# Attention of the first two layers: projections with the tokens in the partitions, and value sums with the values stationary

## What was changed

Queries, keys and values now all come with the tokens in the partitions, in four groups of four units. A group's units hold pieces of up to four of the old units (`load_group`), its moving operand has 512 weight columns, and its two halves of the tokens fill two banks. ScalarE squares, VectorE multiplies by the gains, sums the squares per head, rotates the first 16 features and scales the keys; ScalarE copies the queries out, and TensorE turns the tiles. The exponentials are divided by their sums before they are turned, and the value sums run with the values stationary, straight into the layout that the next step wants.

```diff
+GROUP_UNITS = ((4, 5, 4), (5, 1, 4), (10, 1, 4), (15, 2, 2))
+GROUP_TILES = (3, 4, 4)
...
+            def load_group(at, u, s):
...
+                first, step, n = GROUP_UNITS[u // RING - 1]
+                part = u % RING
+                lo = part * D // RING
...
+                unit = t["units"][at + first:at + first + step * (n - 1) + 1:step, :, lo:lo + D // n].rearrange("u p c -> p u c")
+                sp.dma_start(raw[s][:, :].rearrange("p (u c) -> p u c", u=n), unit).then_inc(raw_full[s], d.inc(raw_full[s]))
...
                 for r in range(2):
-                    last = act.activation(a1("sc", (2 * (p % 2) + h) * 512 + r * T, T), bank(h, r * T, T), ACT.Exp,
+                    last = act.activation(bank(h, r * T, T), bank(h, r * T, T), ACT.Exp,
...
+                high(4)
+                spread_gains()
+                for g in range(3):
+                    squares(g)
+                    high(2)
+                    roots(g)
+                    if g:
+                        at = GROUP_AT[g - 1]
+                        turned_tiles(0, at, 2)
+                        turned_tiles(1, at + 2, GROUP_TILES[g - 1] - 2)
                     high()
...
+                    queries(g)
+                    high()
...
-            def attend(p, h):
+            def attend(p):
                 v0, step = PIECES[p][2:4]
-                for r in range(2):
-                    for kc in range(2):
+                for kc in range(2):
+                    for h in range(2):
                         av = A1["v"] + kc * VT * P + v0 + h * step
-                        last = pe.matmul(bank(3, r * P + h * HD, HD), a1("pts", h * 512 + kc * T + r * P, P), arena[:, av:av + HD],
+                        last = pe.matmul(bank(3, T, T)[h * HD:(h + 1) * HD, :], arena[:, av:av + HD], a1("pts", h * 512 + kc * T, T),
                                          start=(kc == 0), stop=(kc == 1))
...
-            def turn_outputs():
-                pe.wait_ge(on_ready, d.next(on_ready))
-                for r in range(2):
-                    last = pe.transpose(bank(3, T + r * P, P), rows_of_y[:, r * P:(r + 1) * P], ident)
...
+                def group_unit(g, part):
+                    s = unit()
+                    if part == 0:
+                        free = slot_free if g < 2 else act_free
+                        pe.wait_ge(free, d.next(free, 2))
+                        next_slot(), next_slot()
                     for half in range(2):
+                        for c in range(2):
+                            at = 2 * part + c, half * P, P
+                            n = GROUP_UNITS[g][2]
+                            hi, lo = (w[s].rearrange("p (u c x) -> p c u x", u=n, c=2)[:, c] for w in (w_hi, w_lo))
+                            last = mm3(group_bank(g, half).rearrange("p (u x) -> p u x", u=n), part_of(h_hi, *at), part_of(h_lo, *at), hi, lo,
+                                       part == 0 and c == 0, part == 3 and c == 1)
...
+                def turn_tiles(g, tiles, b):
+                    for k, j in enumerate(tiles):
+                        for half in range(2):
+                            last = pe.transpose(bank(b, k * T + half * P, P), group_tokens(g, half, j * P, P), ident)
...
-                for j in range(QKT):
-                    linear_unit(h_hi, h_lo, free=None if 4 <= j < 8 else slot_free)
...
-                        beside_tile(j - 1)
-                value_part(0)
-                statistic(QKT - 1).then_inc(stat_ready, d.inc(stat_ready))
...
-                spread()
-                value_part(0)
-                value_part(1)
...
-                scores(0)
-                value_unit()
+                for k in range(6):
+                    last = pe.matmul(bank(2, k * HD, HD), prm[:, P1["qk_g"] + 2 * k:P1["qk_g"] + 2 * k + 1].to_broadcast([P, P]), ident[:, 0:HD],
+                                     start=True, stop=True)
...
+                for g in range(4):
+                    for part in range(4):
+                        group_unit(g, part)
...
+                        if g >= 2 and part == 0:
+                            if g == 3:
+                                pe.wait_ge(qk_ready, d.next(qk_ready, 2))
+                            turn_tiles(g - 2, (0, 1), 0)
+                            turn_tiles(g - 2, range(2, GROUP_TILES[g - 2]), 1)
+                        if g == 3 and part == 2:
+                            pe.wait_ge(qk_ready, d.next(qk_ready, 2))
+                            scores(0)
...
                     turn_scores(p, 1)
+                    if more:
+                        scores(p + 1)
+                    fill()
...
-                    attend(p, 0)
-                    if more:
-                        scores(p + 1)
+                    pe.wait_ge(pts_ready, d.next(pts_ready))
+                    attend(p)
                     fill()
-                    pe.wait_ge(pts_ready, d.next(pts_ready))
-                    attend(p, 1)
-                    fill()
-                    turn_outputs()
...
+            def weights(p, h):
...
+                dve.tensor_tensor(a1("sc", (2 * (p % 2) + h) * 512, 512).rearrange("p (r k) -> p r k", r=2), bank(h).rearrange("p (r k) -> p r k", r=2),
+                                  small[:, c + 4:c + 6].to_broadcast([P, 2, T]), ALU.mult).then_inc(sc_ready, d.inc(sc_ready))
...
+                for g in range(3):
+                    gained(g)
+                    conv_taps(2)
+                    dve.wait_ge(qsd_ready, d.next(qsd_ready))
+                    dve.reciprocal(head_factors(rstd, g), head_factors(rows, g)).then_inc(vec, d.inc(vec))
+                    rope(g)
+                    keys(g)
+                    conv_taps(3)
```

More of the change, by code:

```diff
@@ L31 @@
 HD = 64
+ROPE = 16
 NG1 = 4
@@ L36 @@
 FF1 = 2816 // P
-TAPS_BESIDE = (2, 3, 3, 3, 1, 1, 1, 1, 1, 1, 1)
-K_TILES = ((2, 3), (6, 7), (10,))
+GROUP_UNITS = ((4, 5, 4), (5, 1, 4), (10, 1, 4), (15, 2, 2))
+GROUP_TILES = (3, 4, 4)
+GROUP_KEYS = ((2, 1), (1, 2), (0, 2))
+GROUP_ROPE = ((1, 2), (3, 1), (0, 4))
+GROUP_AT = (0, 3, 7)
+TILE_AT = {0: 0, 5: 1, 10: 2, 1: 3, 2: 4, 3: 5, 4: 6, 6: 7, 7: 8, 8: 9, 9: 10}
 LAG = 3
@@ L200, in ck, with group_bank, group_squares, group_tokens @@
             return arena[0:parts, A1["consts"] + K1[name] + lo:A1["consts"] + K1[name] + lo + n]
+        def group_bank(g, half):
+            return bank(4 + 2 * (g % 2) + half)
+        def group_squares(g):
+            heads = 2 * GROUP_TILES[g]
+            return a1("gates", 16 * T, 1024).rearrange("p (r h d) -> p r h d", r=2, d=HD)[:, :, 0:heads]
+        def group_tokens(g, half, lo, n):
+            return a1("gates", 20 * T + g % 2 * 1024 + half * 512 + lo, n)
+        def head_factors(buf, g):
+            return buf[:, 0:4 * QKT].rearrange("p (r h) -> p r h", r=2)[:, :, 2 * GROUP_AT[g]:2 * (GROUP_AT[g] + GROUP_TILES[g])]
+        def gain_rows(at, n=1):
+            return ck("hsel", at * P, n * P)
+        def angle_rows(k):
+            return ck("hstat", k * ROPE, ROPE)
         def bank(b, lo=0, n=512):
@@ L303, in _ @@
                 sp.dma_start(raw[s][:, :], t["units"][s]).then_inc(raw_full[s], d.inc(raw_full[s]))
+            def load_group(at, u, s):
+                sp.wait_ge(hi_ready, d.next(hi_ready))
+                sp.wait_ge(lo_ready, d.next(lo_ready))
+                first, step, n = GROUP_UNITS[u // RING - 1]
+                part = u % RING
+                lo = part * D // RING
+                if n == 2:
+                    first, lo = first + part // 2, part % 2 * D // 2
+                unit = t["units"][at + first:at + first + step * (n - 1) + 1:step, :, lo:lo + D // n].rearrange("u p c -> p u c")
+                sp.dma_start(raw[s][:, :].rearrange("p (u c) -> p u c", u=n), unit).then_inc(raw_full[s], d.inc(raw_full[s]))
             def load(index, s):
@@ L320, in _ @@
                 for u in range(done, len(order)):
-                    load(at + order[u], (layer * UNITS1 + u) % RING)
+                    s = (layer * UNITS1 + u) % RING
+                    if RING <= u < UNITS_BEFORE:
+                        load_group(at, u, s)
+                    else:
+                        load(at + order[u], s)
                 first, end = layer * UNITS1 + len(order), (layer + 1) * UNITS1
@@ L463, in _ @@
                     act.activation(a1("sg", k * T, T), slot(2 + k), ACT.Sigmoid).then_inc(sg_ready, d.inc(sg_ready))
-                for k in range(QKT):
-                    high()
[L467 to L481, removed]
@@ L482, in _, with spread_gains @@
-                act.activation(rows[:, 0:4 * QKT], bank(0, 0, 4 * QKT), ACT.Sqrt, bias=small[:, 60:61])\
-                    .then_inc(sd_ready, d.inc(sd_ready))
+                act.activation(small[:, 57:58], small[:, 60:61], ACT.Sqrt)
+                def spread_gains():
+                    act.wait_ge(gain_out, d.next(gain_out))
+                    if layer == 0:
```

(141 more changed lines are left out.)

77 lines of the change are left out of this document (26 added, 51 removed).

## The computation

```python
for l in range(DEPTH):                       # DEPTH = 2
    h = _rmsnorm(x, g_mix[l])
    proj = h @ w_in[l]
    gate_pre, a_in, na_qkv, dil_qkv, swa_q, swa_kv = jnp.split(proj, IN_SPLITS, axis=-1)
    y_a = _conformer_conv(a_in, ...)         # 31 taps along the tokens
    y_b = _neighbourhood_attn(_rmsnorm(bq, na_qn[l]), _rmsnorm(bk, na_kn[l]), bv, na_rpb[l])
    cq = _partial_rope(_rmsnorm(cq, dil_qn[l]), cos, sin)      # ck the same with dil_kn
    y_c = _dilated_attn(cq, ck, cv)
    dq = _partial_rope(_rmsnorm(dq, swa_qn[l]), cos, sin)      # dk the same with swa_kn
    y_d = _window_gqa_sink(dq, dk, dv, swa_sink[l])
    ...
# every attention: s = q k^T / 8 + bias; p = exp(s - max); o = (p v) / sum(p)
```

## Where the time went without the edit

| what | value |
|---|---|
| time, median of 3 runs (lowest, highest) | 1494.5 us (1494.16, 1494.53) |
| the profiled execution: time, span | 1493.42 us, 1491.6 us |
| TensorE busy, weight loads busy | 98%, 90% |
| VectorE, ScalarE, GpSimd busy | 43%, 59%, 79% |
| chain of work that ended last | TensorE 93%, VectorE 2%, ScalarE 2% |
| granted clock of TensorE, mean | 1.0 of full speed |
| 24 to 36 us of the span: TensorE busy, DMA share | 10.61 of 12 us, 0.97 |
| 36 to 144 us of the span: TensorE busy, DMA share | 12.00 of every 12 us, 0.37 to 0.70 |

### One profiled run, no edit

The page is one execution under the profiler, slowest core; times in us unless marked ns, Lnnn a source line. Parts: engine busy times, 40 slices in busy tenths (PEclk is TensorE's granted clock), DMA queues, the critical chain, the costliest instruction groups (busy, mean ns, idle before and its releaser), DMA issues.

```text
span 1491.6 us, 30373 instructions
## 1 busy us (share of the span) xinstructions
PE 1468.6 (98%) x10096; PEld 1349.9 (90%) x10096; DVE 639.9 (43%) x1436; ACT 883.4 (59%) x1491; POOL 1183.2 (79%) x926
## 2 busy tenths in 40 slices
PE   8999999999999999999999999999999999999998
PEld 7999998888889999998888889999999999888887
DVE  2552235443444542244444346671473553433333
ACT  5545564766666455646766676776545544755555
POOL 5766677899896666686998969899667799798985
PEclk9999999999999999999999999999999999999999
DMA  6534445455555444344555556455443455455552
GB/s 252 170 127 142 142 151 174 152 201 184 186 188 179 142 142 142 128 168 143 198 186 194 183 194 213 162 175 192 150 133 136 138 188 182 156 192 189 184 193 102
DMA packets 69800, 251.88 MB, mean 169 GB/s; under 512 B 7632, under 2 KB 10192, under 8 KB 69200
## 3 DMA queue, kind: packets, MB, share of 16 engines
q1 hardware_dynamic: 68848, 245.72, 48.6%
q10 hardware_dynamic: 864, 4.92, 0.9%
HBM read 249.56 MB, written 1.05 MB: 168 GB/s over the span
## 4 chain that ended last, share of the span: by engine, by line
PE 93%; DVE 2%; ACT 2%; issue 1%; DMA 1%; POOL 0%; SPq 0%; DVEq 0%; ACTq 0%; POOLq 0%
PE psum L842 20%; PE psum L843 19%; PE psum L844 19%; PE psum L876 17%; PE psum L877 9%; PE psum L984 1%; PE psum L965 1%; PE psum L953 1%; DMA raw<-in_units 1%; PE psum L975 1%; DVE x L1407 1%; PE psum L1040 1%; PE psum L1035 1%; ACT w_hi L379 0%; PE psum L1260 0%
## 5 line engine op out<-in xcount | busy, mean ns | idle before, releaser
L354 POOL TENSOR_TENSOR w_lo<-raw,w_hi 128x512 fp32r<-128x512 f32 x461 | 603.1, 1308 | 293.1 <-ACT w_hi L379 284.8
L355 POOL TENSOR_TENSOR w_lo<-raw,w_hi 128x512 fp32r<-128x512 f32 x461 | 609.5, 1322 | 0.0
L379 ACT ACTIVATE w_hi<-raw 128x1024 fp32r<-128x1024 f32 x461 | 484.6, 1053 | 73.4 <-PE psum L844 61.2
L842 PE MATMUL psum<-both,w_hi 128*128 128x256 f32 x1368 | 398.2, 291 | 4.8 <-DVE arena L1506 2.5
L876 PE MATMUL psum<-both,w_hi 128*128 128x512 f32 x1088 | 388.0, 399 | 0.0
L844 PE MATMUL psum<-both,w_hi 128*128 128x256 f32 x1368 | 386.6, 283 | 0.0
L843 PE MATMUL psum<-both,w_lo 128*128 128x256 f32 x1368 | 386.6, 283 | 0.0
L877 PE MATMUL psum<-both,w_lo 128*128 128x256 f32 x1088 | 305.3, 281 | 0.0
L842 PEld LDWEIGHTS psum<-both,w_hi 128*128 128x128 f32 x1368 | 261.5, 191 | 10.2 <-issue 5.2
L843 PEld LDWEIGHTS psum<-both,w_lo 128*128 128x128 f32 x1368 | 261.8, 191 | 0.6
L844 PEld LDWEIGHTS psum<-both,w_hi 128*128 128x128 f32 x1368 | 261.6, 191 | 0.0
(11 more groups left out here) (274 smaller groups left out, 2075.5 us busy)
## 6 DMA issues: line engine op xcount, KB each, us to landing
raw<-in_units SPq DMA_DIRECT2D x461, 512.0 KB, 3.3
arena<-in_consts ACTq DMA_DIRECT2D x1, 2320.0 KB, 8.8
arena<-in_bias ACTq DMA_DIRECT2D x2, 1024.0 KB, 4.9
arena<-in_consts SPq DMA_DIRECT2D x1, 1657.0 KB, 7.7
out<-arena SPq DMA_DIRECT2D x4, 256.0 KB, 2.6
pre<-in_x SPq DMA_DIRECT2D x2, 256.0 KB, 3.7
arena<-in_x SPq DMA_DIRECT2D x2, 256.0 KB, 5.1
prm<-in_params ACTq DMA_DIRECT2D x2, 153.5 KB, 3.1
```

Source lines behind the costliest of these rows:

```text
L354: pool.tensor_tensor(w_lo[s][:, 0:D // 2], raw[s][:, 0:D // 2], w_hi[s][:, 0:D // 2].bitcast(F32), ALU.subtract)
L355: pool.tensor_tensor(w_lo[s][:, D // 2:D], raw[s][:, D // 2:D], w_hi[s][:, D // 2:D].bitcast(F32), ALU.subtract)\
L379: act.activation(w_hi[s][:, :], raw[s][:, :], ACT.Copy).then_inc(hi_ready, d.inc(hi_ready))
L842: pe.matmul(out, hi, r_hi, start=start, stop=False, **kw)
```

## Forecast, written ahead of the run

TensorE, busy 98% of the span, was taken to bound the kernel. Savings of 4.9, 6.9 and 6.3 us made 18.1 a layer, 36 in all: 1458; with 5 given back, 1463 us, range 1454 to 1477.

## Timing with the edit

Faster: a run takes 2.4% less time than it did.

| | before | after |
|---|---|---|
| time, median (lowest, highest) | 1494.51 us (1494.16, 1494.89) | 1458.3 us (1458.09, 1458.74) |
| ratio | | 0.9758, 95% interval 0.9741 to 0.9775 |
| the profiled execution: span | 1491.6 us | 1456.3 us |
| TensorE busy | 1468.6 us | 1435.8 us |
| VectorE, ScalarE, GpSimd busy | 640, 883, 1183 us | 660, 886, 1184 us |

The medians lie 36.2 us apart, the two profiled executions 35.3. TensorE's busy time fell by 32.8 us; VectorE's rose by 20, the others' hardly changed.

A forecast was written before the change was run, and what follows sets the result against it.

The forecast's parts named there:

- The projections: Queries, keys and values, per layer: 4.9 us less from the units and 6.9 less from the small matmuls.
- the units: Projection stage, per layer: 15 x 2.90 + 5.41 = 48.9 us becomes 16 x 2.75 = 44.0, 4.9 less.
- the small matmuls beside them: Projection stage, per layer: 10.6 us of pairs, lone statistics and spread go, about 3.7 of turns and gain spreads come: 6.9 less.
- The value sums: Attention, per layer: two halves of about 0.9 us plus 0.3 turning become one call of about 1.05; six pieces, 6.3 less.
- the sum: Whole kernel, before the give-back: 18.1 us less a layer, 36 in all, giving 1458 us.
- the give-back of 5 us: Projection groups: 5 us returned for 1 KB loads where DMA is 97% busy and banks freed only after a three-step chain.
- the slower case of the prediction: Projection groups: chain exceeds 11 us; TensorE waits about 5 us at six group starts, 10 for first loads: 1500; slower 0.04.

## Review

### Why the prediction was right, and where it was not

**The cause.** TensorE executed one stream almost without gaps (busy 98% of the span before, 99% after), and the change shortened that stream: by 16.9 us in the attention half of the first layer and by 17.7 in that of the second, 34.6 of the 35.3 us between the two profiled executions. With the new projections alone the kernel took 1469.9 us (24.2 saved), with the new value sums alone 1483.9 (10.0 saved), with both 1458.3 (36.2 saved; 34.8 in a second measurement).

**The projections** (queries, keys and values out of weight units of 512 KB) were forecast at 11.8 us a layer, 4.9 for the units and 6.9 for the small matmuls beside them. In the second layer they came to 12.4. By the rows there, fifteen units of 2.88 became units of 2.72 (2.4), and a unit of 128-column matmuls of 5.41 became one of 2.72 (2.7). The small matmuls gave the largest part, the remaining 7.3: seven pairs of a sum of squares and a swap of rotation partners (0.87 each), four lone sums of squares (0.44 each) and the spread of the inverse roots (2.5) went, and 22 turns of tiles (some 2.7) and a wait of 0.2 came. The six matmuls that lay the gains out across the partitions cost almost nothing of their 1.45 us there, since they fill a wait for VectorE that stood at that place before; the prediction had not seen that. In the first layer the projections gained 11.5: four more turns, of the rotation tables, stand in them there (some 0.6), and of the wait 0.4 is left. Width is the smallest of the three parts: with the 512-column matmuls split in two the kernel took 1464.45 us, and its second layer 2.4 more.

**The value sums** were forecast at 6.3 us a layer and came to 5.35. A piece, two heads of attention, became 0.74 shorter (18.45 to 17.71) and not 1.05: between the units around it the new call takes 1.20 (from the last matmul of one unit at 510.88 to the second of the next at 512.32, less two starts of 0.12) where 1.05 was estimated, and the turn of the result had taken 0.21, not 0.3. Six pieces make some 4.5. The other 0.9 was not in the sum: two pieces, in which a sum for the convolution branch stands, became 1.11 and 1.26 shorter (19.68 to 18.57 and 19.84 to 18.58), because TensorE had stopped ahead of these sums (0.16 and 0.30 by the list of waits) and no longer does. These stops were still there with the new projections alone and gone with the new value sums alone, so it is the value sums that removed them.

**The step that failed** is the give-back of 5 us, for loads in 1 KB pieces and for banks (the buffers that TensorE writes its sums to) that come free late. Without it the sum was 1458, and 1458.3 was measured. Both halves of it were wrong:

- The idle 1.4 us of TensorE between 24 and 36 us was put down to the loads because DMA was 97% busy there. The trace names another engine, and the same wait stands in the second layer. TensorE's rows of the kernel before, first and second layer:

```profile
33.05 0.36 PE L842 MATMUL psum<-both,w_hi 128*128 128x256 f32 x1 [1.39 <-DVE arena L1506]
...
467.01 0.36 PE L842 MATMUL psum<-both,w_hi 128*128 128x256 f32 x1 [1.09 <-DVE arena L1506]
```

VectorE's product frees the banks after the convolution branch, and it waits for a sigmoid on ScalarE. In the second layer that sigmoid starts 0.03 us after TensorE's last matmul has ended, so no load holds it back and the 1.09 is the step itself. In the first layer it starts 0.34 after (32.00 against 31.66): ScalarE had waited 4.62 us for a load until 28.40 and worked without a gap from there to the sigmoid. So about 0.3 of the 1.4 goes back to a load, and 1.1 does not. In the kernel after, the wait is gone in the second layer, and in the first 0.4 is left, behind a load that ScalarE waited for until 28.36. In the windows (busy us and count of TensorE, weight loads, VectorE, ScalarE, GpSimd; clock, DMA share, GB/s) the row of the kernel before is

```profile
24.00:36.00 12.00, 10.61 (x89) 10.44 (x89) 0.92 (x3) 4.89 (x6) 11.96 (x10) 1.00 0.97 389
```

and that of the kernel after

```profile
24.00:36.00 12.00, 11.58 (x86) 10.96 (x86) 3.94 (x10) 6.38 (x8) 11.96 (x10) 1.00 1.02 379
```

DMA is busier than before (1.02 against 0.97), its packets rose from 69,800 to 80,036 over the run, and TensorE idles less. With the groups' weights loaded in whole 4 KB rows the kernel was no faster (1460.6 us).

- The chain over ScalarE, VectorE and ScalarE does end in time. The projections come in four groups that use two pairs of banks in turn, so the third group needs those of the first. In ScalarE's timeline after, second layer, the first group's queries and values are out at 468.2, and the second group's squares start when its last matmul has ended:

```profile
467.90 0.28 ACT L547 ACTIVATE arena<-psum 128x128 f32<-128x128 f32 x1
...
471.62 1.09 ACT L530 ACTIVATE arena<-psum 128x512 f32<-128x512 f32 x2 [1.60 <-PE psum L924]
```

The third group's first matmul starts at 471.42: a margin of 3.2 us in a group of 11. The margin is real and no larger. With 4.9 us of other VectorE work put into the chain, these copies ended 4.1 us later after the layer's first turn, and TensorE waited 0.8 for them, about 4.1 less 3.2; the later groups waited more, 3.9 us in each layer, and the kernel took 1468.9 us. So the slower case of the prediction, a chain longer than a group, was the right danger, and the kernel lies 3.2 us on the safe side of it.

That the time met the sum so closely is partly luck: in the second layer the projections came out 0.6 better and the value sums 0.95 worse, in the first both came out worse (0.3 and 0.95), and the saving of the medians is 36.2 in one measurement and 34.8 in another, where the sum had 36.

### What to carry to other kernels

Where one engine's stream is full, price a change by the distances between starts in that stream, the switches to small matmuls included; here small matmuls of other shapes beside the large ones were worth three times the wider moving operand. Before giving time back for a busy resource, read which engine ended the idle time: a high DMA share beside an idle engine is not yet a cause. Then follow that engine's own waits one step further back, since a part of the idle time may be a load's after all. And before moving work into a chain that frees buffers, read its margin from the end of its last step to the next use; an engine that works through its stream in order, as ScalarE does here, carries a late step into the next round.

### What the runs showed of the hardware

The granted clock fell to the lower of its levels (1.2 of 2.4 GHz) between 18 and 30 us in four of the eight kernels profiled: with the groups' weights loaded in whole 4 KB rows (the whole-row kernel, for about 3 us), with the 512-column matmuls split into 256 columns, with six more convolution taps in VectorE's chain (late keys), and with the new value sums alone. It did not in the other four: before, after, after once more, and the new projections with the old value sums. All eight had the same idle of 2.3 us before it, which ended at about 22 us, behind a weight unit. Why some fell was not settled. In the whole-row kernel the fall cost 1.4 us in TensorE's starts, of which 0.9 was left later on.

A VectorE operation on two operands in SBUF took from 0.42 to 1.59 us in the same place. In the whole-row kernel, VectorE in the third layer, a late and a prompt one:

```profile
1174.98 1.59 DVE L1952 TENSOR_TENSOR arena<-arena,mixf 128x256 f32<-128x256 f32 x1
...
1181.84 0.43 DVE L1952 TENSOR_TENSOR arena<-arena,mixf 128x256 f32<-128x256 f32 x1
```

and GpSimd beside the first:

```profile
1173.73 1.30 POOL L397 TENSOR_TENSOR w_lo<-raw,w_hi 128x512 fp32r<-128x512 f32 x1
1174.98 1.30 POOL L398 TENSOR_TENSOR w_lo<-raw,w_hi 128x512 fp32r<-128x512 f32 x1
```

The late one starts with a GpSimd subtraction and ends 0.3 after it; the prompt one starts between two subtractions, of which one ends at 1181.64 and the next starts at 1182.42. In the changed kernel the same VectorE operation started at 1173.23, 0.02 before a subtraction: it took 0.42, and the subtraction 1.56 instead of 1.30. The Trainium skill, "SBUF — State Buffer", section "SBUF: two separate sides", has a VectorE operation with two inputs in SBUF and a GpSimd operation that reads SBUF share a port pair as an exclusive lock: whichever starts first holds it for its whole instruction. The rows agree. From the row of 16 matmuls at 1137.97 in the whole-row kernel to the next turn of the tokens at 1245.98 it is 108.0 us; the same stretch takes 108.0 in three of the eight kernels (whole rows, 256 columns, late keys) and 106.9 in the other five, in code that none of them changed. In those three the longest of the 16 such VectorE operations takes 1.58 to 1.59 us and TensorE waits 1.3 us in all for VectorE's low parts that follow; in the other five the longest takes 1.29 to 1.30, and the wait is 0.4. So a kernel that reaches this layer with another phase between the two engines differs by 1.1 us, the size of an effect that one may be tempted to explain by the edit.
